# Attention steps issued in pairs on TensorE, inside an eight-core encoder-block kernel

## The chip, the cores and the metric

The kernel runs on the 8 cores of one Trainium2 chip. All cores run the same program on different data, and no core talks to another. The metric is the device time in microseconds (us) of the slowest core; lower is better.

## What is computed

One layer of a hybrid encoder over x of shape (4, 8192, 1024), float32:

```
h = rms_norm(x) ; z = h @ w_in                      # 1024 -> 2568 columns
A = u * (W_s LN(v) + b)                             # gated MLP heads, 128-position blocks
B = softmax(q k^T / 8 + c[t] - c[s]) v,  s <= t     # 8 heads of 64, c = cumsum(log sigmoid(f))
x = x + concat(A, B) @ w_out
a = causal depthwise conv (width 3) of (rms_norm(x) @ w_up)     # 2 x 2816 channels
x = x + (silu(a_gate) * a_val) @ w_down
out = rms_norm(x)
```

## The kernel before

Two cores share one batch row. A core computes keys and values for all 8192 positions, and queries, attention and the feed-forward part for 8 of the 16 segments of 512 positions (its "own" segments).

**Front part**, up to about 860 us: normalisation, the z projection, the gated heads, and conversion of weights to bf16. A short part to about 981 us computes attention for a few halo positions. The change touches neither.

**Main part**, from about 982 us. It runs two streams of work in one instruction order.

The first stream is attention. `Steps` lists 1152 steps: own segment i (0 to 7), head pair hp (0 to 3), key block kb (0 to 8i+7) of 128 keys. Step s has three pieces:

- `scores(s)` on TensorE (L1398): two matmuls of 64 rows x 128 x 512 queries, one per head of the pair, on the two halves of the rows. They write half of a four-bank PSUM area, chosen by s % 2. In the last four key blocks of a head pair (the diagonal steps) two 128-row matmuls add the causal mask (L1403), and fewer queries are covered.
- the exponential on ScalarE (L790), 128x1024 f32 from PSUM to the bf16 tile PT, of which there are 6 (NPT).
- `values(s)` on TensorE (L1418): up to 8 matmuls, 128x128 stationary, 65 columns moving, accumulated in one PSUM accumulator per head pair. It reads VP, the values times a decay weight, made once per four steps by VectorE (L1029) and GpSimd (L1188) from VR, which comes by DMA. `normalise` on VectorE (L1042 to L1047) empties the accumulator into OB at the end of a head pair; the next head pair's first `values` waits for it.

The second stream, called linear, is everything else: `Plan` lists 553 chunks in a fixed order. Their kinds are OT (transposes of attention outputs, copied by ScalarE to OUTT, L734), WO (8 matmuls with w_out, L1459, added to X by VectorE, L1076), T (8 transposes, L1468, copied by ScalarE to HT, L747), UP (8 matmuls with w_up, L1501, copied by ScalarE to the tile AG, L766), and DN (22 matmuls with w_down, L1511, added to X by VectorE, L1076). In the first segment there is also AT (L1487), whose result goes through two small VectorE instructions on AHALO. Per segment the order is OT, WO of the next segment (8 chunks) and DN (8 chunks) of this one, T, then UP (44 chunks). All chunks share two PSUM banks in turn, so chunk c+2 can start only when chunk c has been emptied.

For each channel block j there are two UP chunks. On VectorE each has three taps (L1128, L1132, L1135) on AG and Y (4 buffers each); after the second one the gate of block j-1 follows: ScalarE's tanh (L780), then L1082 and L1085 on VectorE. GpSimd writes two columns of AG (L1206). The copy of the first UP chunk of block j to AG waits for L1082 of block j-2, and the first tap of that chunk waits for the copy. During WO and DN ScalarE also takes sums of squares of X (L709, L717), 1024 columns each.

`Plan` gives each chunk a cost in units of one 512-column matmul (UP 8, WO 8, DN 22, T and OT 2.2, AT 2) and spreads the chunks evenly over the steps that follow the first 36: its own arithmetic gives 3.706 units per step. `fin[c]` is the step in which TensorE is due to finish chunk c, `done_by(s, n)` the chunks due by step s, and `run_linear(s)` issues linear matmuls up to the target of step s. ScalarE and VectorE run through the same list, each in its own program order: ScalarE takes the exponential of step s and then the chunks due by s - 1. What remains of the list after step 1151 (from about 2955 us: the last WO, DN, UP and DN) runs without attention.

The order on TensorE before is: scores of step s+1, values of step s-2, linear up to the target of step s. Only in the first step of a head pair does linear come ahead of values. The scores of step s wait for the exponential of step s-2, which last read that half of PSUM.

## Time and profile before

| | |
|---|---|
| median of 3 runs | 3206.65 us (3205.63 to 3212.82) |
| the profiled execution's own time | 3210.66 us |
| its span on the slowest core (core 5) | 3209.1 us |
| spans of the 8 cores | 3167.6 to 3209.1 us |
| mean granted TensorE clock by core | 0.906 to 0.925 |
| busy share on core 5: TensorE, VectorE, ScalarE, GpSimd | 79%, 61%, 57%, 16% |
| attention steps with their linear work | about 982 to 2955 us |

Busy shares are means over the whole span. The stages of the main part differ, so they have to be read stage by stage: windows on the span, then the instructions in order of time inside one window. In the trace PE is TensorE's matmuls, PEld its weight loads, DVE is VectorE, ACT ScalarE, POOL GpSimd. The end of a matmul is modelled, so a group's length holds a part beyond the start of the next group; the spacing of starts is the safer figure.

### The profile page before, as it was taken

The numbers are of one execution on the slowest core, as the hardware profiler recorded it, in microseconds if no ns is written. First come the engines' busy times: TensorE is split into PE (matmuls) and PEld (weight loads), VectorE is DVE, ScalarE is ACT, GpSimd is POOL, SyncE is SP. The second block draws the span as 40 slices with busy tenths as digits, with TensorE's granted clock in tenths as the row PEclk, the third lists the DMA queues.
The fourth block names the chain that finished last, engine by engine and source line by source line (L and its number), as shares of the span: only waits on it lengthen the run. The fifth ranks groups of instructions, "written<-read, shape, count | busy, mean of one in ns | idle before, by whom it ended". The sixth has DMA issues, their size and how long they took to land.

```text
span 3209.1 us, 66440 instructions; the slowest of 8 cores (3167.6 to 3209.1 us)
## 1 busy us (share of the span) xinstructions
PE 2534.0 (79%) x21326; PEld 1136.5 (35%) x21326; DVE 1946.9 (61%) x3452; ACT 1813.7 (57%) x2350; POOL 528.7 (16%) x644
## 2 busy tenths in 40 slices
PE   0666586657837878898898998889989989988866
PEld 0323232323424333333343343334333333433322
DVE  2534554456423677359738936973993796398485
ACT  2333344343205766677776777767777777766221
POOL 0000000000002222223222322322332232222010
PEclk9878787788857899999999999999999999999999
DMA  7363636443173332234325323431532443152230
GB/s 211 112 202 120 188 128 197 160 162 112 47 276 130 102 116 90 79 96 138 108 61 164 108 82 101 145 104 47 169 101 85 115 138 100 50 169 87 64 101 33
DMA packets 233837, 384.93 MB, mean 120 GB/s; under 512 B 18704, under 2 KB 181008, under 8 KB 230304
## 3 DMA queue, kind: packets, MB, share of 16 engines
q1 hardware_dynamic: 233504, 380.69, 37.2%
q8 instruction: 185, 3.03, 0.4%
q14 instruction: 148, 1.21, 0.1%
HBM read 319.15 MB, written 61.47 MB: 119 GB/s over the span
## 4 chain that ended last, share of the span: by engine, by line
PE 38%; DVE 31%; issue 15%; ACT 6%; DMA 5%; SPq 2%; DVEq 2%; ACTq 0%; PEldq 0%
PE PS L1511 9%; DVE Y L1132 7%; DVE Y L1128 7%; PE PS L1418 6%; PE PS L1398 6%; PE PS L1244 4%; PE PS L1459 4%; PE PS L1249 3%; DVE Y L1082 3%; PE PS L1501 3%; DMA WST<-w_up 2%; DVE VP L1029 2%; DVE ACTT L1085 2%; ACT DUMP L571 2%; ACT AG L766 1%
## 5 line engine op out<-in xcount | busy, mean ns | idle before, releaser
L790 ACT ACTIVATE PT<-PS 128x1024 bf16<-128x1024 f32 (+3 forms) x1152 | 1113.1, 995 | 310.5 <-PE PS L1398 256.9
L1501 PE MATMUL PS<-HT,WR 128*128 128x512 bf16 x2816 | 773.4, 394 | 154.7 <-ACT AG L766 106.0
L1188 POOL TENSOR_TENSOR VP<-VR,WG 128x520 bf16<-128x520 bf16 x288 | 382.7, 1329 | 1586.0 <-ACT WG L703 981.9
L1418 PE MATMUL PS<-VP,PT 128*128 128x65 bf16 x8832 | 485.6, 197 | 11.3 <-DVE OB L1047 10.5
L1398 PE MATMUL PS<-QR,KR 64*128 64x512 bf16 (+2 forms) x2304 | 452.6, 389 | 51.6 <-ACT PT L790 49.8
L1418 PEld LDWEIGHTS PS<-VP,PT 128*128 128x128 bf16 x8832 | 352.1, 99 | 257.7 <-issue 255.4
L766 ACT COPY AG<-PS 128x512 f32<-128x512 f32 x352 | 206.9, 594 | 338.7 <-DVE Y L1082 320.5
L1501 PEld LDWEIGHTS PS<-HT,WR 128*128 128x128 bf16 x2816 | 233.9, 100 | 376.8 <-issue 234.6
L1511 PE MATMUL PS<-WD,ACTT 128*128 128x512 bf16 x1408 | 351.3, 378 | 4.8 <-DVE ACTT L1085 4.8
L1206 POOL COPY AG<-AHALO 128x2 f32<-128x2 f32 x352 | 155.1, 456 | 1039.5 <-DVE Y L1082 744.7
L1128 DVE TENSOR_SCALAR Y<-AG,WC,BC 128x512 f32<-128x512 f32 x352 | 284.1, 807 | 54.5 <-ACT AG L766 45.6
L1244 PE MATMUL PS<-WIN,HTA 128*128 128x512 bf16 (+1 forms) x1600 | 288.1, 338 | 33.5 <-ACT VA L642 33.5
L1029 DVE TENSOR_TENSOR VP<-VR,WG 128x520 bf16<-128x520 bf16 x288 | 206.5, 717 | 176.8 <-PE PS L1418 167.0
L1398 PEld LDWEIGHTS PS<-QR,KR 64*128 64x128 bf16 x2304 | 114.1, 93 | 518.2 <-issue 512.6
L1132 DVE SCALAR_TENSOR_TENSOR Y<-AG,WC,Y 128x512 f32<-128x512 f32 x352 | 274.8, 781 | 37.4 <-DVE Y L1128 0.9
L1135 DVE SCALAR_TENSOR_TENSOR Y<-AG,WC,Y 128x512 f32<-128x512 f32 x352 | 271.0, 770 | 37.1 <-DVE Y L1132 0.5
L1076 DVE TENSOR_TENSOR X<-X,PS 128x512 f32<-128x512 f32 (+1 forms) x130 | 89.2, 686 | 298.5 <-PE PS L1511 186.6
L1229 PE MATMUL PS<-ident,HBA 128*128 128x128 bf16 x512 | 47.5, 248 | 265.0 <-DVE HBA L832 250.8
L1249 PE MATMUL PS<-HTA,WIN 128*128 128x512 bf16 x768 | 200.7, 415 | 4.1 <-DVE VSTG L924 2.7
L1244 PEld LDWEIGHTS PS<-WIN,HTA 128*128 128x128 bf16 x1600 | 129.0, 103 | 189.3 <-issue 85.6
L1511 PEld LDWEIGHTS PS<-WD,ACTT 128*128 128x128 bf16 x1408 | 118.2, 97 | 105.9 <-issue 7.4
L1459 PE MATMUL PS<-WR,OUTT 128*128 128x512 bf16 x512 | 141.7, 402 | 17.5 <-ACT OUTT L734 17.0
(155 smaller groups left out, 1949.9 us busy)
## 6 DMA issues: line engine op xcount, KB each, us to landing
WR<-wusc SPq DMA_DIRECT2D x176, 512.0 KB, 3.6
VR<-vsc SPq DMA_DIRECT2D x288, 130.0 KB, 2.5
KR<-ksc SPq DMA_DIRECT2D x288, 128.0 KB, 2.2
XA<-x SPq DMA_DIRECT2D x15, 2048.0 KB, 11.5
WST<-w_up SPq DMA_DIRECT2D x44, 512.0 KB, 7.5
WR<-wosc SPq DMA_DIRECT2D x16, 1024.0 KB, 4.9
X<-x SPq DMA_DIRECT2D x8, 2048.0 KB, 9.0
out<-X SPq DMA_DIRECT2D x32, 512.0 KB, 5.1
```

The source lines that it names most:

```text
L790: a.activation(out=PT[s % NPT][:, :, d * 128:512], in_=sc[:, :, d * 128:512], func=AF.Exp).then_inc(s_exp, 1)
L1029: v.tensor_tensor(out=VP[0][n % NPR][:, :].rearrange("p (b c) -> p b c", b=8), in0=VR[n % NVR][:, :].rearrange("p (b c) -> p b c", b=8), i ...
L1128: v.tensor_scalar(out=Y[u % 4][:, :], in0=AG[u % 4][:, 2:514], scalar1=WC[:, cj, 2:3], scalar2=BC[:, cj:cj + 1], op0=ALU.mult, op1=ALU.add ...
L1132: v.scalar_tensor_tensor(out=Y[u % 4][:, :], in0=AG[u % 4][:, 1:513], scalar=WC[:, cj, 1:2], in1=Y[u % 4][:, :], op0=ALU.mult, op1=ALU.add ...
L1135: v.scalar_tensor_tensor(out=Y[u % 4][:, :], in0=AG[u % 4][:, 0:512], scalar=WC[:, cj, 0:1], in1=Y[u % 4][:, :], op0=ALU.mult, op1=ALU.add ...
L1188: p.tensor_tensor(out=VP[1][n % NPR][:, :].rearrange("p (b c) -> p b c", b=8), in0=VR[n % NVR][:, :].rearrange("p (b c) -> p b c", b=8), i ...
L1244: i = pe.matmul(b[:, 0:w], lhsT=ht[:, k, t * 128:(t + 1) * 128], rhs=WIN[:, k, c0:c0 + w], start=(k == 0), stop=(k == 7))
L1249: i = pe.matmul(b, lhsT=WIN[:, k, c0:c0 + 128], rhs=ht[:, k, :], start=(k == 0), stop=(k == 7))
L1398: r = pe.matmul(PSUM[:, o + d * 128:o + 512], lhsT=KR[n % NKR][kr, (kb % 4) * 128:(kb % 4 + 1) * 128], rhs=QR[m % NQR][kr, d * 128:512], s ...
L1418: r = pe.matmul(PSUM[:, o:o + 65], lhsT=PT[s % NPT][:, e, q * 128:(q + 1) * 128], rhs=VP[q // 2][n % NPR][:, (kb % 4) * VW + 65 * e:(kb % ...
L1501: r = pe.matmul(b, lhsT=WR[:, q % 4, k * 256 + y * 128:k * 256 + (y + 1) * 128], rhs=HT[:, k, :], start=(k == 0), stop=(k == 7))
L1511: r = pe.matmul(b, lhsT=ACTT[:, k, x * 128:(x + 1) * 128], rhs=WD[:, k, y * 512:(y + 1) * 512], start=(k == 0), stop=(k == NCH - 1))
```

## The change

Steps are issued two at a time. TensorE issues scores(s+2) and scores(s+3), then values(s) and values(s+1), then the linear matmuls of two slots (for the first pair of a head pair, linear ahead of values). The scores of an even step now wait for the exponential of the step just before it, and those of an odd step for nothing; both halves of the score area are thus filled after both have been read. ScalarE handles linear chunks only after the exponential of an odd step, those due by s - 2. The distances at which VectorE and GpSimd prepare weights and values (in steps) grow by two, and `normalise` is placed one step earlier.

```diff
-    PV_LAG = 2
-    V_AHEAD, WGE_AHEAD, WGD_AHEAD = 5, 8, 11
+    PV_LAG = 1
+    V_AHEAD, WGE_AHEAD, WGD_AHEAD = 7, 10, 13
...
-                upto = plan.done_by(s - 1, lin)
+                upto = plan.done_by(s - 2, lin) if s % 2 else lin
                 for c in range(lin, upto):
                     linear(c)
                 lin = upto
...
-                if s >= 2:
-                    pe.wait_ge(s_exp, s - 1)
+                if s >= 2 and s % 2 == 0:
+                    pe.wait_ge(s_exp, s)
...
             scores(0)
-            for s in range(NST + PV_LAG):
-                if s + 1 < NST:
-                    scores(s + 1)
-                z = s - PV_LAG
-                if z >= 0 and st.steps[z][2] == 0:
-                    run_linear(s)
-                    values(z)
+            scores(1)
+            for s in range(0, NST, 2):
+                if s + 2 < NST:
+                    scores(s + 2)
+                    scores(s + 3)
+                if st.steps[s][2] == 0:
+                    run_linear(s + 1)
+                    values(s)
+                    values(s + 1)
                 else:
-                    if z >= 0:
-                        values(z)
-                    run_linear(s)
+                    values(s)
+                    values(s + 1)
+                    run_linear(s + 1)
+            run_linear(NST + 1)
             for _ in lin:
                 pass
```

## Rows read from the trace of the kernel before

**Rows 1.** The page's first lines: span, busy time and share, and count per engine.

```profile
span 3209.1 us, 66440 instructions; the slowest of 8 cores (3167.6 to 3209.1 us)
PE 2534.0 (79%) x21326; PEld 1136.5 (35%) x21326; DVE 1946.9 (61%) x3452; ACT 1813.7 (57%) x2350; POOL 528.7 (16%) x644
```

**Rows 2.** Windows: span; busy (count) of PE, PEld, DVE, ACT, POOL; clock; DMA share, GB/s.

```profile
2135.30:2233.30 98.00, 97.40 (x890) 41.64 (x890) 32.19 (x59) 70.08 (x81) 23.23 (x17) 0.98 0.23 69
...
2242.60:2405.00 162.40, 146.24 (x1287) 60.27 (x1287) 145.24 (x201) 119.21 (x157) 49.19 (x66) 0.97 0.42 133
1084.00:1302.00 218.00, 170.66 (x1735) 78.12 (x1733) 163.46 (x277) 137.03 (x179) 49.85 (x71) 0.93 0.32 101
```

**Rows 3.** Two of the same windows, the exponentials (L790) alone: span, busy (count), clock.

```profile
2135.30:2233.30 98.00, 62.63 (x65) 0.98 0.23 69
...
2242.60:2405.00 162.40, 91.00 (x93) 0.97 0.42 133
```

**Rows 4.** VectorE's timeline, UP stage: start, us, engine, line, tiles, count, [idle before].

```profile
2307.56 0.68 DVE L1082 SCALAR_TENSOR_TENSOR Y<-AG,Y 128x512 f32<-128x512 f32 x1
...
2309.15 1.34 DVE L1128 TENSOR_SCALAR Y<-AG,WC,BC 128x512 f32<-128x512 f32 x1
...
2312.74 0.54 DVE L1128 TENSOR_SCALAR Y<-AG,WC,BC 128x512 f32<-128x512 f32 x1
...
2314.91 0.68 DVE L1082 SCALAR_TENSOR_TENSOR Y<-AG,Y 128x512 f32<-128x512 f32 x1
```

**Rows 5.** Timeline of one step in a DN stage.

```profile
2183.27 0.39 PE L1398 MATMUL PS<-QR,KR 64*128 64x512 bf16 x2
2183.59 0.30 PEld L1418 LDWEIGHTS PS<-VP,PT 128*128 128x128 bf16 x8 [0.23 <-issue]
...
2183.82 1.02 ACT L790 ACTIVATE PT<-PS 128x1024 bf16<-128x1024 f32 x1 [0.52 <-PE PS L1398]
2183.82 0.56 PEld L1511 LDWEIGHTS PS<-WD,ACTT 128*128 128x128 bf16 x4
...
2184.81 0.10 PEld L1398 LDWEIGHTS PS<-QR,KR 64*128 64x128 bf16 x2 [0.42 <-issue]
```

**Rows 6.** Timeline, the main part's first instructions: two score groups in a row.

```profile
982.01 0.61 PE L1398 MATMUL PS<-QR,KR 64*128 64x512 bf16 x4 [0.67 <-ACT OUTTH L696]
```

**Rows 7.** Timeline of DN steps around two sums of squares in a row.

```profile
2189.14 1.05 ACT L709 ACTIVATE AG<-X 128x1024 bf16<-128x1024 f32 x1
...
2190.43 1.06 ACT L717 ACTIVATE AG<-X 128x1024 bf16<-128x1024 f32 x1
2190.75 0.10 PEld L1398 LDWEIGHTS PS<-QR,KR 64*128 64x128 bf16 x2 [0.42 <-issue]
...
2191.49 2.83 ACT L790 ACTIVATE PT<-PS 128x1024 bf16<-128x1024 f32 x3
...
2192.61 0.12 PEld L1398 LDWEIGHTS PS<-QR,KR 64*128 64x128 bf16 x2 [0.95 <-issue]
```

**Rows 8.** ScalarE's timeline in the UP stage.

```profile
2308.34 0.59 ACT L766 COPY AG<-PS 128x512 f32<-128x512 f32 x1 [1.16 <-DVE Y L1082]
2308.82 1.95 ACT L790 ACTIVATE PT<-PS 128x1024 bf16<-128x1024 f32 x2
...
2315.68 0.59 ACT L766 COPY AG<-PS 128x512 f32<-128x512 f32 x1 [2.08 <-DVE Y L1082]
...
2319.88 0.42 ACT L703 ACTIVATE WG<-WG 128x224 f32<-128x224 f32 x1
```

**Rows 9.** T stage, timeline: TensorE's wait before the first UP chunk.

```profile
2242.70 1.44 PE L1501 MATMUL PS<-HT,WR 128*128 128x512 bf16 x3 [1.25 <-ACT HT L747]
```

**Rows 10.** Timeline of the first segment's UP stage.

```profile
1262.91 0.81 PE L1501 MATMUL PS<-HT,WR 128*128 128x512 bf16 x3 [1.10 <-DVE AHALO L1118]
...
1266.44 0.58 ACT L766 COPY AG<-PS 128x512 f32<-128x512 f32 x1
```

**Rows 11.** The page's costliest groups: busy, mean ns | idle before, releaser.

```profile
L1418 PE MATMUL PS<-VP,PT 128*128 128x65 bf16 x8832 | 485.6, 197 | 11.3 <-DVE OB L1047 10.5
```

## The prediction

> **What bounds the kernel now.** I read the busy shares first [rows 1]. TensorE at 79% is no bound by itself, so I cut the main part into stages by windows and looked in each for an engine without idle time. Two kinds of stage alternate. In WO and DN TensorE is busy 97.4 of 98.0 us and VectorE 32 [rows 2]; with 65 exponentials in the window [rows 3] a step takes 1.51 us. In UP VectorE is busy 145 of 162.4 us [rows 2] over 93 steps [rows 3], 1.75 us a step; its cycle of one channel block is 2314.91 - 2307.56 = 7.35 us [rows 4], times 22 blocks 161.7 us, the whole stage, and I take the tenth that it idles for the short gaps between dependent instructions. So a faster TensorE gives nothing in UP and everything in WO and DN. Each kind occurs six times with attention beside it. The first segment's UP stage takes 218 us for its 105 planned steps and fills no engine (TensorE 171, VectorE 163) [rows 2]: a chain of latencies. The timeline then gives the parts of a step.
>
> **What a pair saves on TensorE.** By starts in one DN step [rows 5]: scores to values 2183.59 - 2183.27 = 0.32 us, values to linear 0.23, four linear matmuls to the next scores 0.99, together 1.54. At 2.4 GHz, the level granted almost throughout here (0.98) [rows 2], 512 columns take 0.213 and four 0.85, so 0.13 goes where 128-row matmuls give way to 64-row ones. What a second score group costs right behind a first is shown once: four score matmuls span 0.61 us [rows 6] where two span 0.39 [rows 5], so 0.22. At the plan's mean of 3.706 linear matmuls a step before costs 0.32 + 0.23 + 0.79 + 0.13 = 1.47, two steps 2.94. After, a pair costs 0.32 + 0.22 + 2 x 0.23 + 7.41 x 0.213 + 0.13 = 2.71. Saving: 0.23 us. Diagonal pairs save nothing: the mask matmuls between the score groups keep every turn. WO and DN of a segment are 64 + 176 units, 240 / 3.706 = 65 steps or 32 pairs, less a tenth for the diagonal, 29. Six stages give 174, the first segment's WO some 10 more: 184 x 0.23 = **-43 us**.
>
> The Trainium skill, "TensorE: Matmul & The Clock Gate", section "Part 3: Packing small matmuls — row/col tiling", says that a weight load overlaps running matmuls only if it is for another row group. By that rule the third load of a pair's scores would wait for the first matmul; it is rival (c).
>
> **What the pair costs: the round trip.** Scores now wait for the exponential just before. The loop: scores to exponential 0.55 [rows 5]; the second exponential starts (2.83 - 1.02) / 2 = 0.91 later [rows 7] and lasts 1.02 [rows 5]; the next scores load follows an exponential's end by 0.12 (2191.49 + 1.00 to 2192.61) [rows 7]. Sum 2.60, against TensorE's 2.71, or 2.62 in pairs with 7 matmuls. It fits with 0.1 to spare. What ScalarE does beyond 2.60 - 2 x 0.91 = 0.78 a pair now delays scores. In DN that is the sums of squares, seven of 1.05 us a segment, two of them together. Single: 0.91 + 0.91 + 1.05 = 2.87, 0.16 over TensorE's pair; less the spare it loses 0.1, five times. The double adds 1.29 (2189.14 to 2190.43) [rows 7]: 4.16, loses 1.35. Before it cost 2192.61 - 2190.75 - 1.32 = 0.54, 1.32 being a step with three linear matmuls. Net 0.5 + 1.35 - 0.54 = 1.3 a segment, six times: **+8**. Bounds 0, if the spare swallows them, and 42 x 1.05 = 44; I take the walked value, which counts both sides of the loop. The decay weights' exponential (0.42) [rows 8] now falls inside a pair; some 10 times in these stages, at 0.3: **+3**.
>
> **UP stage.** ScalarE idles 2.08 us ahead of a block's first copy with four exponentials in the block, 1.16 with five [rows 8]. Following the plan's due steps through both ScalarE orders, the 126 intervals between such copies hold four exponentials 86 times and five 40 times before; after, four 105 times, six 20 times, two once. Four fits as before. Six needs 2 x 0.91 more plus one bare round trip (1.02 + 0.12 + 0.55 - 0.91 = 0.78), 2.60. Where the extra pair stands ahead of the first copy, 2.60 - 2.08 = 0.52 is too much, and the copy has about 0.1 of cover (it ends at 2308.93, the tap starts at 2309.15) [rows 4, 8]: 0.4 lost. Where it stands ahead of the second copy, that one ends 0.48 + 1.82 + 0.78 + 1.82 + 0.6 = 5.5 after the first began; VectorE wants it 4.4 after (2308.34 to 2312.74) [rows 4, 8]: 1.1 lost. Half and half, 20 x 0.75 = **+15**. Bounds 0 and 20 x 2.60 = 52. What is late next is the tap, then the gate, then ScalarE's next copy; TensorE has 7.35 - 2.16 x 2.71 = 1.5 us of slack a block behind them.
>
> **Turnovers (OT and T).** There TensorE waits for ScalarE's copies, 1.25 us ahead of the first UP chunk for one [rows 9]. Now a copy may stand behind one exponential more, +0.9, but fewer separate steps are threaded between. I can't place the boundaries: -3 to +3 a segment; I take +0.5, six times: **+3**, bounds -18 and +18.
>
> **First segment's UP.** From TensorE's release to the end of the second copy it takes 1266.44 + 0.58 - 1262.91 = 4.1 us [rows 10]. In pairs: 8 x 0.213 = 1.7 of matmuls, 0.54 + 0.46 + 0.13 = 1.13 for the pair between them, on average 0.4 more for two exponentials, 0.6 of copy: 3.9. From -0.3 to +0.9 a block, 22 blocks: I take **0**, bounds -7 and +20.
>
> **The rest.** VP and VR are made two steps earlier and consumed two steps earlier; the DMAs behind SyncE keep their distances: 0. Normalise has about two linear slots of cover instead of two single ones; TensorE waited 10.5 us for it in all [rows 11]: **-2**, bounds -10 and 0. The 36 steps without linear work run on the 2.60 loop: **+1**, bounds 0 and 18 x 0.78 = 14. The front part and the tail after 2955 us are untouched.
>
> Sum: -43 + 8 + 3 + 15 + 3 + 0 - 2 + 1 = **-15 us**. The profiled execution took 3210.66 (span 3209.1, 1.6 around it), 4.0 above the median of the runs. Against the median: 3206.65 - 15 = **3191.7 us**.
>
> **Rivals.** (a) *ScalarE becomes the bound in UP (slower).* For it: VectorE needs the copy within 0.1 us of the earliest that it can come [rows 4, 8], and every copy now sits behind two exponentials. Against: the four-exponential block keeps 2 us. The sum without the UP term is -30; with 126 + 22 blocks it decides from 30 / 148 = 0.2 us lost a block on. At 0.4: 3206.65 - 30 + 59 = 3236. (b) *The round trip takes the saving in WO and DN (slower).* If it is 2.85 and not 2.60, a pair gains 0.09, 17 us in place of 43: +11, 3218. For it: 0.1 to spare; against: every piece of it is a measured row. (c) *The second score group is no cheaper (no change).* At 0.32 the saving is 0.13 a pair, 24 us: +4, 3211. Against it the 0.22 [rows 5, 6], which is one place with modelled ends. (d) *Turnovers shorten and squares hide (faster):* -15 - 21 - 8 = -44, 3163.
>
> **How the numbers follow.** Forecast 0.44, (a) 0.22, (b) 0.12, (c) 0.11, (d) 0.11. A measurement of this kernel tells 0.2%, 6.4 us, from no change. Faster: the forecast less its near end, and (d): 0.52. Same: (c) and edges, 0.15. Slower: (a), (b), an edge: 0.33. The forecast's own range is 3175 to 3208; the range for 8 in 10 reaches to (a) and (d): 3158 to 3242.
>
> **What would show it.** Right: WO and DN stages of 65 steps near 91 us, not 98; groups of four score matmuls 0.61 long; UP stages near 164 us, with L1128 waiting for L766 about 1 us in three or four blocks of 22. Wrong: L1128 waiting for L766 in most blocks (a); TensorE waiting for L790 ahead of most score pairs in DN (b); values loads 0.64 behind a pair's first scores (c). Most exposed is the round trip: that ScalarE, asked for nothing but two exponentials, gives TensorE leave again within 2.60 us.

## The result, and the profile after

The changed kernel took **3177.66 us** (median of 4 runs, 3175.88 to 3182.48), the kernel before 3206.14 us (4 runs, 3203.64 to 3212.82): ratio **0.9907 (95% interval 0.9893 to 0.9921)**, 28.5 us faster. Forecast were 3191.7 us and -15 us. The direction was right and the time inside the range, but the gain forecast was about half of the one measured. Runs here and below in which the cores of one die showed a lower clock than the others are left out.

The page's first lines of the changed kernel, to be read against [rows 1]:

```profile
span 3175.5 us, 65507 instructions; the slowest of 8 cores (3143.3 to 3175.5 us)
...
PE 2408.5 (76%) x20968; PEld 1143.4 (36%) x21326; DVE 1940.4 (61%) x3452; ACT 1785.8 (56%) x2350; POOL 513.0 (16%) x644
...
PEclk9888787888855899999999999999999999999999
...
L1398 PE MATMUL PS<-QR,KR 64*128 64x512 bf16 (+2 forms) x2304 | 369.8, 390 | 122.2 <-ACT PT L790 112.8
...
L1418 PE MATMUL PS<-VP,PT 128*128 128x65 bf16 x8832 | 390.6, 198 | 7.2 <-DVE OB L1047 7.2
```

and the scores line on the page of the kernel before:

```profile
L1398 PE MATMUL PS<-QR,KR 64*128 64x512 bf16 (+2 forms) x2304 | 452.6, 389 | 51.6 <-ACT PT L790 49.8
```

The 21326 weight loads are those of before; 358 matmul records are missing from this trace, so its busy time of TensorE is not compared with [rows 1], and durations below are taken from weight loads where they can be. The scores lines show the price of the change: TensorE stands 112.8 us in front of scores because an exponential isn't ready, where it stood 49.8 before. The page says nothing on where that time hurts. The line of values answers to [rows 11]: the wait for the emptied accumulator went from 10.5 to 7.2 us. In the clock's row two slices stand at 5, the second of them 953 to 1032 us, where the main part starts; the last paragraph of this section comes back to it.

So I cut the main part of every core at the first weight loads of its stages (a stage of UP ends at the first OT, one of WO and DN at the first T). Means over the 8 cores, in us; "main part" runs from the first scores to the end:

| stretch | before | after | difference | forecast |
|---|---|---|---|---|
| first scores to first WO (36 steps without linear work) | 45.4 | 58.2 | +12.8 | +1 |
| first WO to first UP | 50.6 | 54.5 | +3.9 | -2 |
| first UP stage | 218.0 | 194.4 | **-23.5** | 0 |
| six WO and DN stages | 586.1 | 553.9 | **-32.2** | -30 |
| OT and T beside attention, six times | 82.6 | 87.1 | +4.5 | +3 |
| six UP stages | 992.4 | 1001.1 | +8.7 | +15 |
| tail without attention | 249.8 | 249.3 | -0.5 | 0 |
| main part | 2224.9 | 2198.5 | -26.4 | -15 |

(The forecast's -2 for normalise has no stretch of its own.) The stages hold 26.4 of the 28.5 us. The main term was met. Two terms of opposite sign were missed: the start and the first UP stage. Windows of core 4, the slowest, for the start, the first UP stage, one WO-and-DN stage and one UP stage. Columns as in [rows 2], which holds the last three of before:

```profile
975.90:1030.90 55.00, 39.18 (x368) 20.97 (x369) 16.88 (x48) 33.31 (x44) 16.26 (x12) 0.50 0.39 146
...
1089.00:1284.00 195.00, 153.36 (x1703) 75.41 (x1729) 159.91 (x274) 129.74 (x175) 46.65 (x71) 0.97 0.34 108
...
2114.50:2204.40 89.90, 87.39 (x840) 40.55 (x857) 33.83 (x63) 65.37 (x79) 20.39 (x16) 1.00 0.24 72
...
2212.60:2380.40 167.80, 139.82 (x1283) 62.41 (x1308) 145.99 (x202) 119.82 (x159) 46.39 (x66) 0.95 0.41 131
```

and the start of before, which the forecast never opened:

```profile
982.00:1023.50 41.50, 31.16 (x340) 18.29 (x341) 16.97 (x47) 31.75 (x42) 15.22 (x11) 0.76 0.53 193
```

**WO and DN** lasts 89.9 us in this window in place of 98.0, with TensorE still busy throughout. The two windows are of different cores; the mean of the six stages over all cores fell from 97.7 to 92.3 us, which is less (forecast: near 91). Timeline of four pairs in that window, with a double sum of squares just ahead of them; it answers to [rows 5] and [rows 7]:

```profile
2167.29 0.14 PEld L1398 LDWEIGHTS PS<-QR,KR 64*128 64x128 bf16 x4 [1.87 <-issue]
2167.32 0.61 PE L1398 MATMUL PS<-QR,KR 64*128 64x512 bf16 x4 [1.41 <-ACT PT L790]
...
2170.19 0.12 PEld L1398 LDWEIGHTS PS<-QR,KR 64*128 64x128 bf16 x4 [0.42 <-issue]
...
2170.73 0.55 PEld L1418 LDWEIGHTS PS<-VP,PT 128*128 128x128 bf16 x16 [0.42 <-issue]
...
2172.84 0.12 PEld L1398 LDWEIGHTS PS<-QR,KR 64*128 64x128 bf16 x4 [0.42 <-issue]
...
2175.71 0.11 PEld L1398 LDWEIGHTS PS<-QR,KR 64*128 64x128 bf16 x4 [0.42 <-issue]
...
2178.36 0.12 PEld L1398 LDWEIGHTS PS<-QR,KR 64*128 64x128 bf16 x4 [0.42 <-issue]
```

Pairs follow one another by 2.65 us with seven linear matmuls (2170.19 to 2172.84, 2175.71 to 2178.36) and 2.87 with eight (2172.84 to 2175.71); the forecast's formula gives 2.62 and 2.83. From the first scores to values it is 2170.73 - 2170.19 = 0.54 us, the forecast's 0.32 + 0.22 to the digit. Behind two sums of squares TensorE waits 1.41 us for the exponential (forecast 1.35), behind a single one not at all here. Over the six stages of all cores, the median full pair with seven linear matmuls fell from 2.87 to 2.65 us and that with eight from 3.08 to 2.87; there are 160 full pairs a core, so this is some 34 us. Their means stand above these medians by 0.07 us before and by 0.11 after, which is the longer waiting and takes some 7 us back.

**UP stages.** Waits in the window 2213 to 2380 of the changed kernel (engine, line waited for: us in total, times, longest us):

```profile
DVE Y L1128 <- ACT AG L766: 9.3, 4, 6.2
```

and in the UP window of the kernel before:

```profile
DVE Y L1128 <- ACT AG L766: 0.7, 1, 0.7
```

6.2 of the 9.3 us is the stage's first tap; the rest is the lump that the forecast described: two pairs of exponentials between a block's copies. One of them, ScalarE and VectorE by start:

```profile
2325.75 0.59 ACT L766 COPY AG<-PS 128x512 f32<-128x512 f32 x1 [2.08 <-DVE Y L1082]
2326.23 1.95 ACT L790 ACTIVATE PT<-PS 128x1024 bf16<-128x1024 f32 x2
...
2328.87 1.94 ACT L790 ACTIVATE PT<-PS 128x1024 bf16<-128x1024 f32 x2 [0.69 <-PE PS L1398]
2330.69 0.59 ACT L766 COPY AG<-PS 128x512 f32<-128x512 f32 x1
...
2331.46 0.55 DVE L1128 TENSOR_SCALAR Y<-AG,WC,BC 128x512 f32<-128x512 f32 x1 [1.23 <-ACT AG L766]
```

Between a block's two copies stand two pairs of exponentials with a bare round trip (0.69) between them, and the second copy ends 2330.69 + 0.59 - 2325.75 = 5.5 us after the first began, the forecast's figure; VectorE waits 1.23 (forecast 1.1). Over the six stages of all cores such waits, counted beyond 0.1 us and without each stage's first tap, add up to 11.9 us a core in 14.6 places (forecast 15 in 20); before it was 0.4 us in 1.5.

**The first UP stage** has no lump to look for. Each of its channel blocks passes a ring: VectorE's small AHALO instruction (L1118) frees a PSUM bank, TensorE does the second UP chunk, ScalarE copies it, VectorE runs the taps and the gate, and then comes to the next AHALO. Waits in the window 1078 to 1298 of the kernel before:

```profile
PE PS L1501 <- DVE AHALO L1118: 36.0, 20, 4.5
...
DVE Y L1128 <- ACT AG L766: 21.9, 14, 3.7
...
DVE ST L1042 <- PE PS L1418: 7.7, 4, 2.8
```

and 1089 to 1284 of the changed one:

```profile
PE PS L1501 <- DVE AHALO L1118: 22.3, 19, 2.6
...
DVE Y L1128 <- ACT AG L766: 12.2, 12, 3.9
...
DVE ST L1042 <- DVE AHALO L1118: 0.7, 2, 0.3
```

Both sides wait less for each other; so the ring itself became shorter. The third line of each is `normalise` (L1042), which stands between the taps on VectorE: before it waited 7.7 us for values of TensorE, after no wait for TensorE is left in this stage. One turn of the ring after, on TensorE, to be set against the turn of [rows 10]:

```profile
1162.99 0.38 PE L1501 MATMUL PS<-HT,WR 128*128 128x512 bf16 x1 [1.40 <-DVE AHALO L1118]
1163.30 0.61 PE L1398 MATMUL PS<-QR,KR 64*128 64x512 bf16 x4
1163.84 0.67 PE L1418 MATMUL PS<-VP,PT 128*128 128x65 bf16 x16
1164.35 1.67 PE L1501 MATMUL PS<-HT,WR 128*128 128x512 bf16 x7
```

One pair cuts the chunk into two pieces (1 + 7). Before, with linear pieces of three or four matmuls, this chunk came in three pieces in all 160 turns measured, with scores and values between them each time. The ring's pieces, means over 20 blocks of all cores (160 turns), us:

| kernel | AHALO to first load of chunk | first to last load | to copy | copy to tap | tap to gate | gate to AHALO | period |
|---|---|---|---|---|---|---|---|
| before | 0.12 | 3.13 | 1.00 | 1.41 | 2.25 | 1.40 | 9.90 |
| after | 0.12 | 2.55 | 1.00 | 1.12 | 2.19 | 1.40 | 8.96 |
| e3 | 0.12 | 2.69 | 1.07 | 1.05 | 2.26 | 1.40 | 9.18 |
| e4 | 0.12 | 2.63 | 0.93 | 1.08 | 2.19 | 1.40 | 8.94 |
| e6 | 0.12 | 2.88 | 0.94 | 1.27 | 2.17 | 1.40 | 9.37 |

(e3, e4 and e6 are experiments below; what is missing to the period, 0.6, is the two AHALO instructions themselves.)

These means mix two clock levels. In the kernel before, TensorE's granted clock over this stage was 0.93 (mean of the cores), and 35 of the 160 turns ran in part at the lower level; after, it was 0.98 and 7 turns did. The turns that ran at the upper level alone:

| kernel | turns | first to last load | copy to tap | period |
|---|---|---|---|---|
| before | 125 | 2.72 | 1.59 | 9.63 |
| after | 153 | 2.50 | 1.14 | 8.93 |
| e3 | 144 | 2.56 | 1.07 | 9.08 |
| e4 | 160 | 2.63 | 1.08 | 8.94 |
| e6 | 141 | 2.69 | 1.34 | 9.23 |

Of the 0.94 us that the period lost, 0.70 is there at one clock level; the other 0.24, some 5 us of the stage, comes with the fewer turns at the lower level (4.58 us from first to last load before, against 2.72). Whether the clock fell because TensorE stood longer in this ring, or the ring was longer because of the clock, these runs don't separate. And of the 0.70, only 0.22 lies in the chunk. The larger part, 0.45, lies between copy and tap: in 72 of the 125 turns before, VectorE was still at earlier work when the copy had ended, and the tap started 1.6 us behind it on average. The waits in `normalise`, 7.7 us or 0.35 a block, all stand ahead of this tap and are a part of that.

**The start.** In the 36 steps without linear work the exponential and its round trip have nothing to hide behind. Timeline of the changed kernel there:

```profile
988.55 1.03 PE L1398 MATMUL PS<-QR,KR 64*128 64x512 bf16 x4
989.31 1.94 ACT L790 ACTIVATE PT<-PS 128x1024 bf16<-128x1024 f32 x2 [0.91 <-PE PS L1398]
991.39 1.04 PE L1398 MATMUL PS<-QR,KR 64*128 64x512 bf16 x4 [1.37 <-ACT PT L790]
...
994.24 0.61 PE L1398 MATMUL PS<-QR,KR 64*128 64x512 bf16 x2 [0.81 <-ACT PT L790]
```

A full pair takes 2.84 us (988.55 to 991.39) and TensorE and ScalarE take turns in it: while one works, the other waits. The scores of step 36 came 39.7 us after the first scores before and 50.2 after (means over cores), the first WO at 45.4 and 58.2. TensorE's granted clock stands at 0.50, the 1.2 GHz level, in the first of the windows above, against 0.76 before.

### The profile page after: what moved, and what is told of

It reads as the page before. It is cut to its first block, busy times and chain, and to the rows that moved or that the text cites. A ratio compares the mean times of both kernels' runs of the same rounds, so it can differ in the third digit from the quotient of the medians.

```text
span 3175.5 us, 65507 instructions; the slowest of 8 cores (3143.3 to 3175.5 us)
## 1 busy us (share of the span) xinstructions
PE 2408.5 (76%) x20968; PEld 1143.4 (36%) x21326; DVE 1940.4 (61%) x3452; ACT 1785.8 (56%) x2350; POOL 513.0 (16%) x644
## 4 chain that ended last, share of the span: by engine, by line
PE 37%; DVE 27%; issue 16%; ACT 10%; DMA 5%; SPq 2%; DVEq 1%; ACTq 0%; another core or an unknown queue 0%; PEldq 0%
PE PS L1511 8%; DVE Y L1132 6%; PE PS L1398 6%; DVE Y L1128 6%; PE PS L1418 5%; ACT PT L790 5%; PE PS L1244 4%; PE PS L1459 4%; PE PS L1249 3%; PE PS L1501 3%; DVE Y L1082 3%; DMA WST<-w_up 2%; ACT DUMP L571 2%; DVE VP L1029 2%; ACT AG L766 1%
## 5 line engine op out<-in xcount | busy, mean ns | idle before, releaser
L790 ACT ACTIVATE PT<-PS 128x1024 bf16<-128x1024 f32 (+3 forms) x1152 | 1081.5, 992 | 300.6 <-PE PS L1398 245.6
L1501 PE MATMUL PS<-HT,WR 128*128 128x512 bf16 x2637 | 688.1, 397 | 161.3 <-ACT AG L766 113.0
L1188 POOL TENSOR_TENSOR VP<-VR,WG 128x520 bf16<-128x520 bf16 x288 | 367.9, 1277 | 1523.7 <-ACT WG L703 975.8
L1398 PE MATMUL PS<-QR,KR 64*128 64x512 bf16 (+2 forms) x2304 | 369.8, 390 | 122.2 <-ACT PT L790 112.8
L1501 PEld LDWEIGHTS PS<-HT,WR 128*128 128x128 bf16 x2816 | 255.4, 101 | 464.7 <-issue 263.0
L1418 PEld LDWEIGHTS PS<-VP,PT 128*128 128x128 bf16 x8832 | 324.4, 100 | 234.2 <-issue 229.6
L1418 PE MATMUL PS<-VP,PT 128*128 128x65 bf16 x8832 | 390.6, 198 | 7.2 <-DVE OB L1047 7.2
L1128 DVE TENSOR_SCALAR Y<-AG,WC,BC 128x512 f32<-128x512 f32 x352 | 274.4, 779 | 75.3 <-ACT AG L766 66.0
L1511 PE MATMUL PS<-WD,ACTT 128*128 128x512 bf16 x1328 | 313.4, 379 | 9.0 <-DVE ACTT L1085 4.8
L1398 PEld LDWEIGHTS PS<-QR,KR 64*128 64x128 bf16 x2304 | 77.6, 94 | 360.7 <-issue 352.2
L1229 PEld LDWEIGHTS PS<-ident,HBA 128*128 128x128 bf16 x512 | 39.0, 112 | 290.3 <-issue 285.9
```

The source lines that it names most:

```text
L790: a.activation(out=PT[s % NPT][:, :, d * 128:512], in_=sc[:, :, d * 128:512], func=AF.Exp).then_inc(s_exp, 1)
L1128: v.tensor_scalar(out=Y[u % 4][:, :], in0=AG[u % 4][:, 2:514], scalar1=WC[:, cj, 2:3], scalar2=BC[:, cj:cj + 1], op0=ALU.mult, op1=ALU.add ...
L1188: p.tensor_tensor(out=VP[1][n % NPR][:, :].rearrange("p (b c) -> p b c", b=8), in0=VR[n % NVR][:, :].rearrange("p (b c) -> p b c", b=8), i ...
L1398: r = pe.matmul(PSUM[:, o + d * 128:o + 512], lhsT=KR[n % NKR][kr, (kb % 4) * 128:(kb % 4 + 1) * 128], rhs=QR[m % NQR][kr, d * 128:512], s ...
L1418: r = pe.matmul(PSUM[:, o:o + 65], lhsT=PT[s % NPT][:, e, q * 128:(q + 1) * 128], rhs=VP[q // 2][n % NPR][:, (kb % 4) * VW + 65 * e:(kb % ...
L1501: r = pe.matmul(b, lhsT=WR[:, q % 4, k * 256 + y * 128:k * 256 + (y + 1) * 128], rhs=HT[:, k, :], start=(k == 0), stop=(k == 7))
```

## The experiments

All times are of the whole kernel; each stage figure is the mean over the 8 cores in the profiled run, cut as in the table above. The kernel before took 3205.4 to 3217.3 us on the chip of e1 to e4 (median 3209.6, 7 runs), 3201.9 on that of e5 to e8, and 3205.4 to 3217.8 (and once 3253.0) on that of e9 and e10.

| kernel | time, us | start | to first UP | first UP | WO, DN | OT, T | six UP | main part |
|---|---|---|---|---|---|---|---|---|
| before | 3206.1 | 45.4 | 50.6 | 218.0 | 586.1 | 82.6 | 992.4 | 2224.9 |
| after | 3177.7 | 58.2 | 54.5 | 194.4 | 553.9 | 87.1 | 1001.1 | 2198.5 |
| e1 pairs from step 68 | 3167.7, 3170.6 | 45.1 | 50.7 | 198.2 | 553.5 | 87.0 | 1001.6 | 2185.3 |
| e2 pairs from step 174 | 3189.0 | 45.6 | 49.7 | 218.4 | 552.6 | 87.7 | 1000.5 | 2203.9 |
| e3 linear split | 3208.7 | 58.1 | 56.1 | 199.7 | 559.9 | 87.3 | 1003.8 | 2215.3 |
| e4 scores apart | 3223.6 | 61.4 | 56.2 | 194.8 | 581.8 | 86.3 | 1004.4 | 2234.4 |
| e5 filler matmuls | 3197.3 | 56.3 | 53.7 | 194.5 | 553.6 | 87.0 | 1001.2 | 2201.0 |
| e6 linear pairs only | 3192.6 | 45.0 | 55.1 | 202.1 | 582.5 | 85.8 | 995.6 | 2216.1 |
| e7 copies after even steps | 3376.4 | 58.2 | 55.4 | 213.9 | 586.7 | 90.8 | 1138.8 | 2393.9 |
| e8 e1 with e7's order | 3361.0 | 45.3 | 51.5 | 219.0 | 586.4 | 91.9 | 1133.9 | 2378.3 |
| e9 pairs outside UP | 3158.2 to 3166.0 | 44.6 | 50.3 | 197.6 | 553.4 | 86.2 | 999.0 | 2181.1 |
| e10 e1 again | 3164.4 to 3167.2 | 45.7 | 50.1 | 198.0 | 553.6 | 87.0 | 1001.6 | 2185.4 |

The time of the slowest core also holds the front part. With no edit there it ended on the slowest core between 971.9 us (e6) and 997.7 us (e5), 982.0 before and 975.9 after; so the stages decide, and a single time alone says little below some 20 us.

### e1 and e2: the same change, started later

The old order, distances and waits up to step 68 (e1) or 174 (e2, the end of the first UP stage), pairs from there on:

```diff
+    P0 = 68                                   # e2: 174
-                if s >= 2 and s % 2 == 0:
+                if 2 <= s < P0:
+                    pe.wait_ge(s_exp, s - 1)
+                elif s >= 2 and s % 2 == 0:
                     pe.wait_ge(s_exp, s)
...
-                upto = plan.done_by(s - 2, lin) if s % 2 else lin
+                upto = plan.done_by(s - 1, lin) if s < P0 else plan.done_by(s - 2, lin) if s % 2 else lin
```

> The first 68 steps (no linear work, then the first segment's WO and T) go in the old order, pairs begin after. In the changed kernel these steps took 58 + 54 us (to the first UP matmul), before 45 + 51, means over the cores, and TensorE's granted clock there was 0.50 against 0.76. Theory: with little linear work the bare round trip of two exponentials leaves TensorE idle, its clock stays at 1.2 GHz, and the longer matmuls are on the round trip. Then the stretch goes back to about 96 us and the kernel to about 3161 us, everything later staying as it is (first UP stage 194). Rival: the stretch is not set by the order of steps but by waits for normalise or DMA that moved; then it stays near 112 us and the time near 3177. Second rival: the gain in the first UP stage hangs on what happened before it; then that stage is no longer 194.

> The old order through the whole first UP stage (174 steps), pairs after. Theory: the 23.5 us won in that stage come from the order of steps inside it; then it takes 218 us again, and the kernel about 3161 + 24 = 3185 us. Rival: they come from the earlier preparation of values or from chance in placing; then the stage keeps 194.

e1 took 3167.73 and 3170.62 us, more than the 3161 expected. The start is back at 45.1 us, the first WO part at 50.7, and the first UP stage keeps most of its gain (198.2). e2 took 3189.02; its first UP stage takes 218.4 us as before. Its window on core 4:

```profile
1076.30:1297.20 220.90, 174.54 (x1763) 79.67 (x1764) 162.74 (x282) 135.90 (x176) 49.02 (x70) 0.92 0.31 95
```

and the same stage of e1 on core 2:

```profile
1075.10:1273.80 198.70, 159.19 (x1763) 77.67 (x1764) 161.32 (x281) 131.79 (x177) 46.45 (x71) 0.97 0.34 106
```

What follows: the 20 us of the first UP stage come from the order inside that stage and not from anything that the start hands on to it, and the 12.8 us of the start plus some 4 behind it are the loss of pairs where nothing hides the round trip. Everything behind step 174 is worth the same in all three (WO and DN 552.6 to 553.9).

### e3: linear work in single slots, everything else in pairs

```diff
                     values(s)
+                    run_linear(s)
                     values(s + 1)
                     run_linear(s + 1)
```

> Scores of two steps together as in the changed kernel, but the linear matmuls of the two slots go one slot behind each values group (scores, scores, values, linear, values, linear). Between values and linear matmuls no turn was seen, so in WO and DN nothing should change: six stages at 554 us, UP stages at 1001. In the first UP stage: if it is shorter because a chunk's 8 matmuls are cut by fewer score and values groups (a chunk is ready sooner after its bank is free), it stays at 194 or loses only the 0.23 us of a values group per block, 5 us; if it is the linear slots in one piece that matter, it returns towards 218.

3208.70 us. WO and DN lose 6.0 us against the changed kernel, the first UP stage 5.3 (its chunk takes 2.69 us from first to last load in place of 2.55, and the whole block 9.18 in place of 8.96), six UP stages 2.7. The switches between values and linear were taken as free, because both use all 128 rows, and in full pairs they are: the median pair in WO and DN takes 2.65 us with seven linear matmuls and 2.87 with eight, as in the changed kernel. What the 6 us in WO and DN are stays open. In the first UP stage the chunk is in three pieces again in all 160 turns, as before the change, and yet 18 of the 23.5 us are kept: the number of pieces is not what that stage gains by.

### e4: the scores of a pair apart

```diff
-                    scores(s + 2)
-                    scores(s + 3)
-                    values(s)
+                    scores(s + 2)
+                    values(s)
+                    scores(s + 3)
                     values(s + 1)
                     run_linear(s + 1)
```

> Same waits and same pairs, but the two score groups are no longer neighbours: scores, values, scores, values, linear of two slots (except in a head pair's first pair). This gives back one turn each way and nothing else. Theory (turns between 64-row and 128-row matmuls and the cheap second score group make the gain in WO and DN): a pair costs 0.32 + 0.23 + 0.13 + 0.32 + 0.23 + 1.58 + 0.13 = 2.94 us, as two steps before, and the six WO and DN stages take about 554 + 38 = 592 us; the kernel about 3177 + 38 + a few in the first segment = 3215 to 3225. Rival (the gain comes from linear slots in one piece, or from fewer semaphore waits): the stages stay near 554.

3223.58 us. WO and DN go back to 581.8 us: 28 of the 32 us are lost. Expected were 38, to 592. The full pairs are back at 2.87 and 3.08 us, as before the change; but these longer pairs also hide some of the exponentials' round trip, so that less is lost than the changes between 64 and 128 rows alone would give. TensorE's weight loads of one pair in a DN stage of this kernel:

```profile
2186.27 0.10 PEld L1398 LDWEIGHTS PS<-QR,KR 64*128 64x128 bf16 x2 [0.42 <-issue]
2186.59 0.30 PEld L1418 LDWEIGHTS PS<-VP,PT 128*128 128x128 bf16 x8 [0.23 <-issue]
2186.94 0.10 PEld L1398 LDWEIGHTS PS<-QR,KR 64*128 64x128 bf16 x2
2187.26 0.30 PEld L1418 LDWEIGHTS PS<-VP,PT 128*128 128x128 bf16 x8 [0.23 <-issue]
2187.50 1.21 PEld L1511 LDWEIGHTS PS<-WD,ACTT 128*128 128x128 bf16 x7
2189.13 0.10 PEld L1398 LDWEIGHTS PS<-QR,KR 64*128 64x128 bf16 x2 [0.42 <-issue]
```

A pair with seven linear matmuls takes 2189.13 - 2186.27 = 2.86 us where the neighbouring scores take 2.65: 0.21 us for one more change from 128-row to 64-row matmuls and back. The linear pieces are still two slots long here, so they are not what WO and DN gain by. The first UP stage on the other hand stays at 194.8 us: neighbouring scores are not needed for its gain. One edit tells the two gains apart.

### e5: filler matmuls in the start

Four matmuls per pair, for the steps below 36, into an unused PSUM bank; the output is not touched:

```diff
+                if s < 36:
+                    for _ in range(4):
+                        pe.matmul(bank(6), lhsT=ident[:], rhs=MASKH[:, 0:512], start=True, stop=True)
```

> The changed kernel with four extra matmuls of 512 columns per pair in the first 36 steps, into a PSUM bank that is unused there (their result is used by nothing, the output is the same). They fill 0.85 us of the 1.2 us in which TensorE waits for the two exponentials. Theory: the first 36 steps plus OT lost 13 us because TensorE idled, its granted clock stayed at 0.50 and the matmuls on the round trip took twice as long. Then with more work the clock rises (0.9 or more in that stretch) and the stretch comes down from 58 us towards 48. Rival: the bare round trip at any clock costs it; then the stretch stays at 58 or grows by the extra matmuls.

3197.25 us for the whole kernel, with a main part of 2201.0 against 2198.5. The front part, in which nothing was edited, ended 22 us later on the slowest core, and the tail took 5.4 us more, so the start has to be read by itself. The window of the start on core 2:

```profile
997.70:1050.50 52.80, 41.78 (x438) 21.75 (x439) 16.72 (x48) 32.64 (x43) 16.08 (x12) 0.90 0.41 152
```

and two pairs on core 5:

```profile
996.97 0.61 PE L1398 MATMUL PS<-QR,KR 64*128 64x512 bf16 x4 [0.86 <-ACT PT L790]
...
997.51 1.04 PE L1533 MATMUL PS<-MASKH,ident 128*128 128x512 bf16 x4
...
999.60 0.61 PE L1398 MATMUL PS<-QR,KR 64*128 64x512 bf16 x4 [0.55 <-ACT PT L790]
```

The granted clock rose from 0.50 to 0.90 and a full pair fell from 2.84 to 2.63 us, the forecast's 2.60. The Trainium skill, "TensorE: Matmul & The Clock Gate", section "Part 1: The HAM clock gate (the "warmup" mystery)", says that a monitor of TensorE's activity sets its clock to half or full rate; the clock of these two windows agrees. Yet the stretch fell only from 58.2 to 56.3 us. That is net of what the fillers cost themselves: the last pair of a head pair takes 2.13 us with them, at the full clock, and 2.01 without, at half. The clock is thus at least 2 of the 12.8 us, and most of the rest is there at either level.

### e6: the linear pieces alone, scores and values as before

On the kernel before:

```diff
-                if z >= 0 and st.steps[z][2] == 0:
-                    run_linear(s)
-                    values(z)
-                else:
-                    if z >= 0:
-                        values(z)
-                    run_linear(s)
+                if z >= 0:
+                    values(z)
+                if s % 2:
+                    run_linear(s)
...
-                upto = plan.done_by(s - 1, lin)
+                upto = plan.done_by(s - 1, lin) if s % 2 == 0 else lin
```

> The kernel before, but the linear matmuls of two slots in one piece after every second step; scores and values go step by step as before, and ScalarE takes its linear chunks after the exponential of every even step. Theory for the first UP stage: its loop runs through one UP chunk whose 8 matmuls were cut by 1.9 score and values groups of 0.68 us and are now cut by 0.9 of 1.36 us or of 1.13; the cuts alone give 0.2 to 0.3 us a block, so the stage goes from 218 to about 212. Rival: two score groups ahead of the piece give ScalarE work while TensorE is blocked in it, and that makes the 23 us; then it stays at 218 here. Second rival: the piece alone makes all, 195. WO and DN stages: as many turns as before, 586 (scores apart gave 582).

3192.58 us. WO and DN gain only 3.6 us, the first UP stage 15.9, between what the cuts alone were expected to give (6) and the whole. Its window on core 1:

```profile
1072.60:1276.90 204.30, 170.60 (x1727) 82.19 (x1728) 161.03 (x278) 132.16 (x175) 45.69 (x71) 0.94 0.32 103
```

With e4 this closes the account of WO and DN from both sides: they gain by neighbouring scores (28 of the 32 us), and linear pieces alone are worth 4. For the first UP stage it shows that 16 of the 23.5 us come without neighbouring scores and without any change in the waits of scores. It doesn't show that they come from shorter chunks: at the upper clock level the chunk takes 2.69 us in place of 2.72. What fell is the number of turns at the lower level (19 of 160 in place of 35), copy to tap (1.34 in place of 1.59), and the waits of `normalise` for values (3.0 us in place of 7.7, mean of the cores). It also takes 4.5 us more from the first WO to the first UP, as the changed kernel does (3.9) and e1 doesn't: that loss belongs to linear work in pairs while the stream is being started, too.

### e7 and e8: ScalarE's chunks between the two exponentials

```diff
-                upto = plan.done_by(s - 2, lin) if s % 2 else lin
+                upto = plan.done_by(s - 1, lin) if s % 2 == 0 else lin
```

e7 on the changed kernel, e8 on e1.

> The changed kernel, but ScalarE takes its linear chunks after the exponential of an even step (those due by the step before), thus between the two exponentials of a pair. Theory: the copies come one exponential earlier, but the piece of linear matmuls ends 2.6 us after its pair's first scores and the first exponential 1.6 us after them, so ScalarE often waits for the chunk with the second exponential behind it, and the next scores wait for that: WO and DN, 554, grow by up to 1 us in the pairs where a chunk ends (about 15 a stage, 90 in all), to 570 to 620; UP gains its 9 us back at best. Rival: it is faster everywhere a copy was late, UP 992 and the first UP stage under 190, and WO and DN stay.

> The same place for ScalarE's linear chunks, with the old order in the first 68 steps, whose stretch went back to 96 us. If the two are independent, the time is that of the run before minus 13 to 17 us.

3376.35 and 3361.02 us: e7 is 199 us slower than the changed kernel. WO and DN are about where they were expected; the UP stages are the largest miss of the study. Six UP stages take 1138.8 us, WO and DN 586.7, the first UP stage 213.9. A window of one UP stage on core 2, and a piece of its timeline:

```profile
2331.30:2526.10 194.80, 143.23 (x1308) 64.34 (x1309) 143.31 (x203) 126.49 (x160) 51.46 (x67) 0.95 0.35 113
```

```profile
2399.66 1.67 PE L1501 MATMUL PS<-HT,WR 128*128 128x512 bf16 x7
...
2401.26 0.59 ACT L766 COPY AG<-PS 128x512 f32<-128x512 f32 x1 [1.30 <-PE PS L1501]
...
2402.02 0.55 DVE L1128 TENSOR_SCALAR Y<-AG,WC,BC 128x512 f32<-128x512 f32 x1 [2.26 <-ACT AG L766]
2402.27 1.01 ACT L790 ACTIVATE PT<-PS 128x1024 bf16<-128x1024 f32 x1
...
2403.43 0.61 PE L1398 MATMUL PS<-QR,KR 64*128 64x512 bf16 x4 [2.10 <-ACT PT L790]
```

ScalarE stands 1.30 us in front of a copy whose chunk TensorE finishes only at the end of the pair, and the pair's second exponential, whose scores are long there, stands behind it. TensorE then waits 2.10 us for that exponential: a ring of two engines, each waiting for the other's last piece. That the changed kernel takes the copies after the odd step is a part of its gain. e8 is 15 us faster than e7, as expected: it has nothing to do with the start.

### e9 and e10: pairs only where VectorE isn't the bound, and e1 repeated

e9 issues pairs in steps 68 to 245, 336 to 407, 500 to 571, 662 to 735, 826 to 897 and 990 to 1061, which cover the first UP stage and most of WO and DN, and single steps in the others.

> Pairs only where they paid: from step 68 through the first UP stage, WO, DN and T of every segment; the old order in the first 68 steps and in the UP stages of segments 1 to 6 (step ranges 68 to 246, 336 to 408, 500 to 572, 662 to 736, 826 to 898, 990 to 1062). Theory: the 8.7 us lost in these UP stages come from pairs of exponentials standing ahead of a copy that VectorE waits for; then UP goes from 1001 back to 992, WO and DN stay at 554, and the kernel ends 8 to 9 us ahead of the version with pairs from step 68: 3159 to 3162 us. Rival: the UP stages take up what the stage before shortened, whatever their order; then UP stays at 1001 and the time at 3168.

> The version with pairs from step 68 once more, beside the other on the same chip, because two of its four runs fell out: 3168 to 3171 us, ratio to the kernel before 0.987 to 0.989.

e9: 3158.24, 3164.75, 3165.48 and 3166.02 us, ratio to the kernel before 0.9835 (0.9775 to 0.9895). e10: 3164.42, 3164.69, 3165.02, 3165.41 and 3167.21 us, ratio 0.9842 (0.9798 to 0.9886), a little faster than the 3168 to 3171 expected. Pairs from step 68 on are the best version that these runs can name, some 12 us below the changed kernel on medians of different chips; the main parts of the two differ by 13.1 us (2198.5 and 2185.4). e9 can't be told from e10.

In e9 the stalls of the first tap in the six UP stages fell from 11.9 to 2.0 us a core (14.6 places to 5.1), so the lump was the cause of those. But the stages shortened only by 2 us against the changed kernel. Between the first and the last such tap of the six stages the time fell by 5.9 us (986.0 to 980.1), and VectorE's busy time in it rose from 895.7 to 901.8 us, where the kernel before has 896.8. The 6.1 us are not only longer instructions: 4.7 of them are VP's (84.1 to 88.8 us), of which three more fall into this stretch (140 in place of 137, some 2 us), and 112 taps of L1128 in place of 107 are of the long form (1.3 us and not 0.54), 109 before. The 3.8 us that are left lie at the ends of the stages. An expectation of -9 us was written for this and missed; why the stages stay 6.6 us longer than before, with the same order on TensorE in them, is open. The window of an e9 UP stage on core 6, to set against the last window of the changed kernel:

```profile
2201.20:2368.40 167.20, 146.57 (x1283) 61.56 (x1309) 148.35 (x203) 120.28 (x159) 49.79 (x68) 0.96 0.41 131
```

VectorE is busy 148.35 and not 145.99 us, in about the same time.

## Why the prediction came out as it did

**WO and DN: right, and in the main for the reason given.** Forecast -41 + 8 + 3 = -30 us, measured -32.2. The sum is nearer than its terms: what full pairs save on TensorE is some 34 us (0.21 us in 160 pairs; forecast 0.23 in 174), the longer waits in them some 7 and not 11, and some 5 us more were gained outside of full pairs, for which I have no cause (linear pieces of two slots alone gave 3.6 in e6). The pieces can be read again: 0.54 us from scores to values, pairs of 2.65 and 2.87 us, 1.41 us of waiting behind two sums of squares. e4 takes the neighbouring scores away and with them 28 of the 32, where 38 were expected. Rival (b) needed a round trip of 2.85 us; with the clock at its upper level it is 2.63 (e5). Rival (c) needed 0.32 us for the second score group; it is 0.22, and the four weight loads of a pair's scores are recorded within 0.12 us. By the rule of the Trainium skill that the prediction cites for (c), the third of them should have waited for the first matmul; these rows don't show such a wait.

**Six UP stages: right mechanism, somewhat too dear.** Forecast 20 places at 0.75 us, measured 14.6 at 0.8, 11.9 us. By stage the difference is only +8.7, as the stages' ends differ. Rival (a), a loss in most blocks, is out: with 22 blocks a stage, nine in ten have no stall. e9 adds what I had not said: the stage does not get back what the stalls took. With 10 us of them gone the stages were 2 us shorter.

**OT and T: right as far as it went.** +3 forecast, +4.5 measured; the value had been picked between wide bounds and was not walked.

**First UP stage: the step that failed most, 0 against -23.5 us.** The prediction says "From TensorE's release to the end of the second copy it takes 1266.44 + 0.58 - 1262.91 = 4.1 us" and compares 3.9 with it. The 4.1 is of one block, and of one at the upper clock level: the mean over all 160 turns for the same pieces is 3.13 + 1.00 + 0.59 = 4.72 us, and after it is 4.14. Both of my figures were too low, that for after by 0.24 and that for before by 0.62, so that 4.1 - 3.9 = 0.2 a block is 0.58. And I counted nothing for what stands behind the copy: copy to tap fell from 1.41 to 1.12. Together the period falls by 0.94 us a block, for 22 blocks 20.7 of the 23.5 us. I rounded my 0.2 a block to nothing on top, and the bound of -7 that I kept was far too near.

The sum for the chunk itself was not bad: at the upper clock level it fell by 0.22 us, about the 0.2 that I had worked out. What it left out are two other things. Of the turns before, 35 of 160 ran in part at the lower clock level, after only 7 (0.24 of the 0.94 us). And VectorE came to the second tap late on its own account, with 7.7 us of waits in `normalise` in this stage; copy to tap is 0.45 us shorter at the upper level. e2 (218.4 with the old order there) shows that the place is right. e4 (none lost with scores apart) and e6 (16 of the 23.5 without pairs of scores) show that the cheaper scores are not the reason, and e3 (18 of the 23.5 kept with three pieces a chunk) that the number of pieces isn't either. How much of the rest is the clock and how much is VectorE's order was not tried by a run of its own.

**The start: +1 against +12.8 us.** "The 36 steps without linear work run on the 2.60 loop: +1" was not worked out against the timeline of before, where these steps cost less: step 36 stood at 39.7 us, 2.2 a pair. 18 x 2.60 = 46.8 us would have given +7 from my own figure. And the loss is uneven. A head pair has eight steps here, four full ones and then four diagonal ones, and from the scores of one pair of steps to those of the next it was 1.77, 2.86, 2.32 and 1.83 us before and 3.25, 2.82, 2.95 and 2.01 after (means over all cores). So 7 us lie behind the first pair of the five head pairs, 3 us behind the diagonal ones, and none behind the second, whose loop is the one that I had worked out. The half clock is in this; e5 returned 2 us of it. The last 2 us lie between step 36 and the first linear matmul. The bound that I named, 14, was nearer than the value that I took. The 3.9 us from the first WO to the first UP, for which I had forecast -2, are of the same part of the kernel, and e1 returns them with the rest.

**Normalise.** -2 forecast; the wait went from 10.5 to 7.2 us over the whole kernel.

Put together: with -23.5 in place of 0 and +12.8 in place of +1, the forecast's -15 becomes -27; what is left is small and of both signs. That the result lies in the forecast's own range (3175 to 3208) is luck: errors of 12 and 23 us with opposite signs partly cancelled. No bound in it stood for a first UP stage that gains 23 us, and rival (d), the fast one, isn't what happened: OT and T grew longer and the sums of squares weren't hidden.

## What to carry to other kernels

Price a reordering for each regime in which it will run, and walk every one of them in the trace, those also that look short: 36 steps with nothing to hide a round trip cost 13 us, and a stage that no engine fills was worth 23. Where the order is a latency ring, take each piece as a mean over many turns of the ring, apart for each clock level, and look also at what the engine at the ring's end does while it isn't waiting for the ring; a single turn near the value that one hopes for is no measurement. And where a change wins in some stages and loses in others, it can be switched on by step: pairs from step 68 on took 3165 us where pairs throughout took 3178 (other chips; 13.1 us between their main parts).

## What the runs showed of the hardware

- A change between 64-row scores and 128-row matmuls costs, there and back, 0.21 us (2.86 against 2.65 us a pair, e4). The Trainium skill, "TensorEngine Tiling (Array Packing)", section "Key Properties", says that a change of tiling mode drains TensorE; the 0.21 us agree with a cost of such changes, though no trace here shows the drain itself. Pairs in the changed kernel have one such change where single steps have two.
- With TensorE and ScalarE in turns, the granted clock stood at 0.50 over 55 us, and matmuls put into the gaps brought it to 0.90; that returned only 2 us of 58, net of what these matmuls cost.
- In the first UP stage the clock changed with the order of the instructions: 0.93 before, 0.98 with pairs, 0.99 with pairs and scores apart (e4), 0.95 with linear pairs alone (e6). A chunk of 8 matmuls with two steps' scores and values between took 2.72 us at the upper level and 4.58 in the turns that were in part at the lower one.
- The first tap of VectorE, one instruction of one shape, takes 0.54 or 1.34 us [rows 4]; in the six UP stages some 107 to 112 of 264 a core are of the long form. What makes it was not measured by itself.
- ScalarE's linear chunks placed between the two exponentials of a pair cost 199 us in all (e7), though the copies are no longer (0.59 us): where one waits for TensorE, the exponential behind it is late, and TensorE waits for that in turn (1.30 and 2.10 us in the turn shown).
